# One layer of a diffusion backbone with a routed mixture of experts on eight cores: the identity's load, the first norm's transposes, the zero rows and one expert's weights in another order

## The chip, the cores and the metric

The kernel is one program that runs on all 8 cores of a Trainium2 chip, each core with its own share of the batch and without talking to the others. A core has five engines with instruction streams of their own: TensorE (PE; its weight loads are listed as PEld), VectorE (DVE), ScalarE (ACT), GpSimd (POOL) and SyncE (SP). SyncE, ScalarE and GpSimd also trigger transfers (DMA). In the profile the queue of SyncE's transfers is q1, that of ScalarE's q10, and that of GpSimd's, which alone can cast from float32 to bfloat16 or scatter by an index, is q0. All three are served by the same 16 DMA engines of the core. The metric is the device time of the slowest core in microseconds.

## What is computed

One transformer layer is applied to context tokens (pass 0, four sequences of 256 tokens per core) and to latent tokens (pass 1, 1024 tokens per core). Cut to what this case touches:

```
def _layer(x, mod, ...):
    shift1, scale1, gate1, shift2, scale2, gate2 = [mod[:, i] for i in range(6)]   # mod = silu(cond) @ w_ada + b_ada
    h = _modulate(_rmsnorm(x, norm1_g), shift1, scale1)      # h * (1 + scale) + shift
    z = h @ w_in
    ...                                                      # attention, pooling, gates, w_out
    x = x + gate1 * (merged @ w_out)
    h2 = _modulate(_rmsnorm(x, norm2_g), shift2, scale2)
    x = x + gate2 * _hier_moe(h2)

def _hier_moe(h):        # top-1 of 4 groups, then top-2 of 4 experts in that group
    ...
    hid = silu(t @ expert_w_gate) * (t @ expert_w_up) * gates
    out = hid @ expert_w_down
```

Each of a core's 2048 tokens goes to two of 16 experts.

## The kernel before

The program is written as one list of operations in the order of the work; a small scheduler class deals them out to the five engines in that order and puts a semaphore wait before an operation wherever it reads or overwrites what another engine or a transfer wrote. So the order on every engine is the order in which the lines are written.

**Start.** The weights of both passes go through a ring of five slots of 1 MB (`WRing`, filled by cast transfers from POOL). Its first five units are four column blocks of w_ada, which give shift1 and scale1, and the first block of w_in; making the ring triggers these five. SyncE loads the eight token tiles (`xload`) and constants. The identity matrix (tile `identb`, used by every transpose) is a POOL load written behind the ring. Then come `ada_cols(u)` for u = 0 to 3: 32 small matmuls for each unit into PSUM bank 7, added to the bias into `modT2`; then two operations that form `a1T2` = (1 + scale1) * norm1_g. Only then `run_pass(0)` calls `norm_T`, which does, for each of two blocks of four tiles: sum of squares on ScalarE, `rstd`, scaling of each tile on VectorE into `xn`, 32 transposes on TensorE into four PSUM banks, and an eviction of those banks into `hT` on ScalarE and VectorE in turn, which applies a1T2 and the shift. The projection `qk_M` reads hT.

**From router to experts.** At the end of each pass `out_norm2` computes the second norm and the router. Each token row (1024 bfloat16 values and a few numbers for its gates) is scattered by an indirect transfer from POOL into a table in DRAM, `h2slot`, with 2080 rows for each expert: in pass 1 16 scatters (line 686). Behind an expert's last token there have to be 32 rows of zeros, since experts are later loaded in multiples of 32 rows. Four further indirect transfers (line 700) write them from a zeroed buffer `zt`; each partition writes one row, so one transfer serves four experts: number q serves experts 4q to 4q+3. The row numbers come from `dtab` (built on the host) and the counts `cnt`.

**Experts.** They are taken in the order `ORD`: 0, 4, 8, 12, 1, 5, 9, 13 and so on. `hs_load` loads up to 512 rows of an expert from h2slot with four SyncE transfers into buffers that lie in `hT` (line 1312), waiting for all scatters and all zero rows (`h2keys`). Before the first of them, POOL clears a few columns of each of the seven buffers (`HX`). `T1` transposes the rows, `A_` and `D_` are the gate, up and down matmuls, and the results are scatter-added into the output `y` by POOL (line 1388). The fourth result buffer of every expert is the same one (`screp`), so VectorE waits there for the scatter-add of the expert before. Expert weights come in five buffers: experts 0 and 1 of the order as cast loads from POOL (`L_cast`), all others from a bfloat16 copy in DRAM by ScalarE's queue (`L_bf(i)`, i counts in the order). `L_bf(2)`, the third expert's, is two loads of 2 and 1 MB, written in step 8 of 11 of `out_norm2(1)`; `L_bf(3)` and `L_bf(4)` are written behind the first experts' `hs_load`, and every further one behind the expert whose buffer it takes.

Of the kernel before, what the change touches and what calls it, by code (L numbers as in the profile page):

```python
# [9 lines left out]
AF = mybir.ActivationFunctionType  # L10
# [346 lines left out]
def build_program():  # L357
# [136 lines left out]
    for p in range(2):  # L494
        for u in (0, 1, 2, 3, 6, 4, 5):
            units.append(in_unit(u))
            units += [ada_unit(a) for a in ADA_AT[p].get(u, [])]
        units += tail_units
    W = WRing(S, ring, units)
# [11 lines left out]
    cload(ident[:], ident_d[:, :], 'ident', q='pool')  # L511
# [41 lines left out]

    for u in range(4):
        ada_cols(u)
# [15 lines left out]

    def rms_stat(t0, n):
        S.act(rstd[:, t0:t0 + n], ss[:, t0:t0 + n], AF.Ln, bias=EPS, scale=1.0 / 1024.0)
        S.act(rstd[:, t0:t0 + n], rstd[:, t0:t0 + n], AF.Exp, scale=-0.5)

    def norm_T(aT, shT):
        for blk in range(2):
            banks = [4 * blk + i for i in range(4)]
            for t in range(4):
                tile = blk * 4 + t  # L580
                if t == 0:
                    for t2 in range(4):
                        S.act(KR[:, 8320 + (t2 % 2) * 1024:8320 + (t2 % 2 + 1) * 1024], x1[:, tile + t2, :], AF.Square,
                              accum_out=ss[:, tile + t2:tile + t2 + 1])
                    rms_stat(tile, 4)
                sl = tile % 2
                S.ts('dve', xn[sl][:], x1[:, tile, :], rstd[:, tile:tile + 1], None, ALU.mult, None)
                for c in range(8):
                    bv = PSb[banks[c // 2]].rearrange("p (c t) -> p c t", c=2)
                    S.tr(bv[:, c % 2, t * 128:(t + 1) * 128], xn[sl][:, c * 128:(c + 1) * 128], ident[:])  # L590
            for c in range(8):
                bv = PSb[banks[c // 2]].rearrange("p (c t) -> p c t", c=2)
                dst = hT[:, c, blk * 512:(blk + 1) * 512]
                if c % 2 == 0:
                    S.act(dst, bv[:, c % 2, :], AF.Identity, bias=shT[:, c:c + 1], scale=aT[:, c:c + 1])
                else:
                    S.ts('dve', dst, bv[:, c % 2, :], aT[:, c:c + 1], shT[:, c:c + 1], ALU.mult, ALU.add)
# [1037 lines left out]
```

How the kernel before makes its waits and increments, by code:

```python
        def emit_op(eng, i, v, waited):  # L230
            o = ops[i]
            fn = o['fns'][v] if len(o['fns']) > 1 else o['fns'][0]
            need = {}
            for d in o['deps']:
                s, val, _ = sig[d]
                if val > need.get(s.num, (None, 0))[1]:
                    need[s.num] = (s, val)
            for num in sorted(need):
                s, val = need[num]
                if waited.get(num, 0) < val:
                    eng.wait_ge(s, val)
                    waited[num] = val
            if fn is None:
                assert sig[i] is None, "a left-out operation that signals"
                return
            ins = fn(eng)
            if sig[i] is not None:
                ins.then_inc(sig[i][0], sig[i][2])
# [1 line left out]
        def run_stream(ename, eng):  # L250
# [27 lines left out]
                        arm(n - 1, w)  # L278
                if kind == 'tail':
                    with eng.If_cmp(reg, 0, 'IS_GT'):
                        w2 = dict(waited)
                        for i in body:
                            emit_op(eng, i, 0, w2)
                        if ename == final_wait_eng:
                            for s, v in tail_finals:
                                if w2.get(s.num, 0) < v:
                                    eng.wait_ge(s, v)
                else:
                    arm(len(limits), waited)
            if ename == final_wait_eng:
                for s, v in finals:
                    if waited.get(s.num, 0) < v:
                        eng.wait_ge(s, v)
```

## Time and profile before

| | us |
|---|---|
| median of 3 runs | 1408.43 |
| lowest, highest run | 1401.08, 1410.16 |
| the profiled execution, whole | 1407.04 |
| its slowest core's span (core 4) | 1405.5 |
| the other cores' spans | 1379.4 to 1392.7 |
| TensorE busy on core 4 | 1050.9 (75%) |

A span runs from a core's first instruction to its last. Times in the rows count from the span's start. In a timeline row the first number is the start, the second the busy time; at its end stand, in brackets, how long the engine had stood idle before and what ended that. "POOL", "ACTq" or "SPq" with a DMA operation is the issue of a transfer, not the transfer. "DMA to landing" is the time from that issue until the transfer's semaphore was complete.

### The profile page before, as it was taken

The page shows a single profiled execution, that of the slowest core. Times are in us where ns is not written, and L with a number is a line of the kernel's source. Part 1 is how long each engine was busy: PE and PEld are TensorE (multiplying, and loading weights), DVE is VectorE, ACT ScalarE, POOL GpSimd, SP SyncE. Part 2 cuts the span into 40 slices and gives each one's busy share as a digit, 9 for nine tenths or more (in the row PEclk, how much of TensorE's full clock was granted, in tenths as well). Part 3 has the DMA queues.
Part 4 walks back from the last instruction along what each step waited for, and adds up shares of the span by engine and source line. Part 5 has one row for each costly group of instructions (what it writes and reads, how often), then busy time and mean ns, then how long its engine had stood idle before and what let it go on. Part 6 is the DMA issues. An engine that isn't in the chain of part 4 may idle for free.

```text
span 1405.5 us, 24852 instructions; the slowest of 8 cores (1379.4 to 1405.5 us)
## 1 busy us (share of the span) xinstructions
PE 1050.9 (75%) x7800; PEld 586.5 (42%) x7800; DVE 634.1 (45%) x1414; ACT 617.5 (44%) x988; POOL 532.6 (38%) x449
## 2 busy tenths in 40 slices
PE   0189896699982278698888999998219867868784
PEld 0144343444441233244555664443115445445552
DVE  0155536622286276742223323227616445535554
ACT  2246656632242344447888993224213323333240
POOL 2036322443395398802023124329432213313223
PEclk9999897689996599899999999999559989988998
DMA  9987959977999999999999756789979978879644
GB/s 228 152 112 126 191 127 154 130 151 87 119 171 169 181 202 131 132 123 116 111 112 109 103 90 169 104 120 162 224 243 305 281 167 228 243 199 244 124 88 78
DMA packets 122139, 221.60 MB, mean 158 GB/s; under 512 B 12588, under 2 KB 72012, under 8 KB 121432
## 3 DMA queue, kind: packets, MB, share of 16 engines
q0 software_dynamic: 92480, 127.02, 66.7%
q1 hardware_dynamic: 18408, 48.21, 11.2%
q10 hardware_dynamic: 11056, 44.04, 9.9%
q8 instruction: 89, 1.46, 0.4%
q14 instruction: 106, 0.87, 0.2%
HBM read 273.03 MB, written 89.06 MB: 258 GB/s over the span
## 4 chain that ended last, share of the span: by engine, by line
PE 50%; DMA 13%; issue 12%; DVE 9%; POOL 8%; ACT 5%; POOLq 1%; DVEq 1%; another core or an unknown queue 0%; ACTq 0%; SPq 0%
PE psall L130 28%; PE psall L1351 8%; PE psall L128 6%; DMA y<-screp,effi 5%; POOL ACC L153 4%; PE psall L1377 4%; PE psall L133 4%; DMA ring<-w_ada 3%; DMA X<-x 3%; ACT PL L150 2%; DVE PL L153 1%; POOL PL L153 1%; DVE PL L163 1%; POOL X L153 1%; DVE ACC L153 1%
## 5 line engine op out<-in xcount | busy, mean ns | idle before, releaser
L150 ACT ACTIVATE PL<-psall 128x1024 bf16<-128x1024 f32 x224 | 211.5, 1058 | 22.0 <-PE psall L130 21.5
L130 PE MATMUL psall<-ring,hT 128*128 128x512 bf16 x768 | 181.6, 387 | 0.0
L128 PE MATMUL psall<-X,PL 128*128 128x129 bf16 x1792 | 151.7, 229 | 20.9 <-DVE ACC L163 9.5
L130 PE MATMUL psall<-hT,ring 128*128 128x512 bf16 x640 | 150.0, 389 | 0.8 <-ACT ACC L173 0.8
L1388 POOL DMA_INDIRECT y<-PL,effi x32 | 47.5, 1485 | 257.1 <-DVE PL L1383 148.8
L128 PEld LDWEIGHTS psall<-X,PL 128*128 128x128 bf16 x1792 | 108.8, 101 | 75.6 <-issue 73.3
L153 DVE TENSOR_TENSOR PL<-psall,PL 128x512 f32<-128x512 f32 x64 | 44.0, 691 | 142.5 <-PE psall L130 135.7
L130 PEld LDWEIGHTS psall<-ring,hT 128*128 128x128 bf16 x768 | 73.9, 99 | 80.1 <-issue 5.1
L130 PE MATMUL psall<-ACC,KR 64*128 64x256 bf16 x896 | 93.4, 285 | 12.5 <-ACT PL L150 8.3
L150 ACT ACTIVATE PL<-psall,cpkb 128x512 bf16<-128x512 f32 x64 | 43.5, 687 | 132.4 <-PE psall L130 132.4
L130 PEld LDWEIGHTS psall<-hT,ring 128*128 128x128 bf16 x640 | 63.7, 100 | 79.2 <-issue 8.3
L153 POOL TENSOR_TENSOR ACC<-PL 128x512 bf16<-128x512 f32 x32 | 40.4, 1263 | 112.7 <-DVE PL L153 112.7
L1356 DVE TENSOR_TENSOR xst<-psall,xn 128x256 bf16<-128x256 f32 (+2 forms) x64 | 32.4, 507 | 101.2 <-PE psall L1351 51.2
L169 DVE RECIPROCAL rz<-psall 128x4 f32<-128x4 f32 x64 | 11.4, 179 | 134.7 <-PE psall L128 134.7
L150 ACT ACTIVATE KR<-X 128x1024 bf16<-128x1024 f32 x32 | 33.7, 1057 | 84.1 <-POOL X L153 42.0
L133 PE MATMUL psall<-identb,hT 128*128 128x128 bf16 x512 | 44.9, 236 | 34.0 <-DMA hT<-h2slot 32.8
L173 ACT COPY ring<-psall 128x1024 bf16<-128x1024 bf16 x32 | 32.2, 1012 | 73.4 <-PE psall L133 73.4
L173 ACT COPY ACC<-psall 128x512 bf16<-128x512 bf16 (+2 forms) x56 | 36.1, 647 | 60.3 <-PE psall L133 58.4
L133 PEld LDWEIGHTS psall<-identb,hT 128*128 128x128 bf16 x512 | 43.3, 149 | 42.5 <-issue 36.4
L130 PE MATMUL psall<-ring,ACC 128*128 128x512 bf16 x256 | 60.7, 395 | 0.0
L173 ACT COPY X<-psall 128x1024 bf16<-128x1024 bf16 (+1 forms) x40 | 37.1, 927 | 53.6 <-PE psall L133 43.6
L130 PE MATMUL psall<-ACC,ring 128*128 128x512 bf16 x256 | 60.5, 379 | 0.0
(198 smaller groups left out, 1973.9 us busy)
## 6 DMA issues: line engine op xcount, KB each, us to landing
X<-x SPq DMA_DIRECT2D x32, 512.0 KB, 15.8
ring<-w_in POOLq DMA_DIRECT2D x14, 1024.0 KB, 37.9
ewb<-ew_gate POOLq DMA_DIRECT2D x14, 1024.0 KB, 34.5
ewb<-ew_up POOLq DMA_DIRECT2D x14, 1024.0 KB, 32.2
ewb<-ew_down POOLq DMA_DIRECT2D x28, 512.0 KB, 28.1
ring<-w_ada POOLq DMA_DIRECT2D x12, 1024.0 KB, 37.3
ACC<-ewb ACTq DMA_DIRECT2D x5, 2048.0 KB, 22.0
X<-ewb ACTq DMA_DIRECT2D x3, 3072.0 KB, 22.2
```

The lines of the kernel that those rows point to most:

```text
L128: return self.add('pe', lambda e: e.matmul(out, lhsT, rhs, start=start, stop=stop, skip_group_check=True), [lhsT, rhs], [out])
L130: return self.add('pe', lambda e: e.matmul(out, lhsT, rhs, start=start, stop=stop), [lhsT, rhs], [out])
L133: return self.add('pe', lambda e: e.transpose(out, in_, ident), [in_, ident], [out])
L150: return self.add('act', lambda e: e.activation(out, in_, func, **kw), ins, outs)
L153: return self.add(eng, lambda e: e.tensor_tensor(out, in0, in1, op), [in0, in1], [out])
L163: return self.add('dve', lambda e: e.scalar_tensor_tensor(out, in0, scalar, in1, op0, op1), ins, [out])
L169: return self.add('dve', lambda e: e.reciprocal(out, in_), [in_], [out])
L173: return self.add('act', lambda e: e.copy(out, in_), [in_], [out])
L1351: addv('pe', [(lambda e, nt=nt, lt=lt, kc=kc, bank=bank: e.matmul(PS[bank][:, 0:128 * nt], lt, hsT[:, kc, 0:128 * nt], start=kc == 0, stop ...
L1356: addv('dve', [(lambda e, nt=nt: e.tensor_tensor(hid[:, f, 0:128 * nt], PS[2 + f % 2][:, 0:128 * nt], sil[f % 2][:, 0:128 * nt], ALU.mult) ...
L1377: return lambda e: e.matmul(o_, lt, rh, start=f == 0, stop=f == 3)
L1388: return lambda e: e.indirect_dma_start(out=y[:, :], out_offset=bass.IndirectOffsetOnAxis(ap=effi[0:n, sc:sc + 1].bitcast(U32), axis=0), i ...
```

## The change

1. The load of the identity is written ahead of the ring.
2. `norm_T` is split into `norm_pre(blk)` (squares, rstd, scaling, transposes) and `norm_ev(blk, ...)` (eviction into hT). `norm_pre(0)` of pass 0 is written ahead of the four `ada_cols`; the rest keeps its order, in pass 1 all of it.
3. The zero-row transfers are dealt out differently: number q now serves the experts e with e % 4 == q. The first, which serves experts 0, 4, 8 and 12, signals on a semaphore of its own, the three others on another; `hs_load` of an expert waits for the first, or for the three, instead of for all four.
4. `L_bf(2)` moves from step 8 of `out_norm2(1)` to behind the `hs_load` of the second expert, ahead of `L_bf(3)`.

```
+    S.dma('pool', ident[:], ident_d[:, :], 'ident')
     W = WRing(S, ring, units)
...
     cload(CPB[:], cpk_b[:, :], 'cpkb')
-    cload(ident[:], ident_d[:, :], 'ident', q='pool')
...
+    def norm_pre(blk):
+        banks = [4 * blk + i for i in range(4)]
+        for t in range(4):
+            tile = blk * 4 + t
+            if t == 0:
+                for t2 in range(4):
+                    S.act(KR[:, 8320 + (t2 % 2) * 1024:8320 + (t2 % 2 + 1) * 1024], x1[:, tile + t2, :], AF.Square,
+                          accum_out=ss[:, tile + t2:tile + t2 + 1])
+                rms_stat(tile, 4)
+            sl = tile % 2
+            S.ts('dve', xn[sl][:], x1[:, tile, :], rstd[:, tile:tile + 1], None, ALU.mult, None)
+            for c in range(8):
+                bv = PSb[banks[c // 2]].rearrange("p (c t) -> p c t", c=2)
+                S.tr(bv[:, c % 2, t * 128:(t + 1) * 128], xn[sl][:, c * 128:(c + 1) * 128], ident[:])
+
+    def norm_ev(blk, aT, shT):
+        for c in range(8):
+            bv = PSb[4 * blk + c // 2].rearrange("p (c t) -> p c t", c=2)
+            dst = hT[:, c, blk * 512:(blk + 1) * 512]
+            if c % 2 == 0:
+                S.act(dst, bv[:, c % 2, :], AF.Identity, bias=shT[:, c:c + 1], scale=aT[:, c:c + 1])
+            else:
+                S.ts('dve', dst, bv[:, c % 2, :], aT[:, c:c + 1], shT[:, c:c + 1], ALU.mult, ALU.add)
+
+    norm_pre(0)
     for u in range(4):
         ada_cols(u)
...
-            S.tt('dve', zc, cnt[:].rearrange("p (q k) -> p q k", q=4), bc(dtab[:, 89:93], [128, 4, 4]), ALU.mult)
+            S.tt('dve', zc, cnt[:].rearrange("p (k q) -> p q k", k=4), bc(dtab[:, 89:93], [128, 4, 4]), ALU.mult)
...
-                    in_=zt, in_offset=None)), [zidx[:, q:q + 1], zt], (), (), [('h2z', q)], dma='zf')
+                    in_=zt, in_offset=None)), [zidx[:, q:q + 1], zt], (), (), [('h2z', q)], dma='zf' if q == 0 else 'zg')
...
-            if p == 1 and s_ == 8:
-                L_bf(2)
...
-        norm_T(a1T2[:, :, p], modT2[:, 0:8, p])
+        for blk in range(2):
+            if p == 1 or blk == 1:
+                norm_pre(blk)
+            norm_ev(blk, a1T2[:, :, p], modT2[:, 0:8, p])
...
-        h2keys += [('h2z', q) for q in range(5)]
+        h2keys.append(('h2z', 4))
+        hz = [('h2z', q) for q in range(4)]
...
-                      (), [HI[b]], h2keys, dma=('hs', b))
+                      (), [HI[b]], h2keys + (hz[0:1] if s.e % 4 == 0 else hz[1:4]), dma=('hs', b))
...
         hs_load(srcs[1])
+        L_bf(2)
         L_bf(3)
...
-    dtab[:, 85:89] = 2080.0 * (4 * np.arange(4)[None, :] + quarter) + (part - 32 * quarter)
+    dtab[:, 85:89] = 2080.0 * (np.arange(4)[None, :] + 4 * quarter) + (part - 32 * quarter)
```

On POOL, at the very start of the program (`ring` is the weight ring, `identb` the identity), the order before and after differs so:

```order
 L305 UNCONDITIONAL_BRANCH
+L183 DMA identb<-ident 128x128
 L183 DMA ring<-w_ada 128x8x512 x4
 L183 DMA ring<-w_in 128x8x512
-L183 DMA identb<-ident 128x128
 L183 DMA poolw<-pool_w 128x4x128
 L183 DMA rw<-router_w 128x8x20
```

The identity's load moves past the five weight units.

On TensorE at the start, the matmuls with `scT` are those of the four `ada_cols`, those with `xn` the transposes of the first norm, and those with `ring,hT` the projection:

```order
 L313 UNCONDITIONAL_BRANCH
+L133 MATMUL psall<-identb,xn 128x128 x32
 L130 MATMUL psall<-scT,ring 128x2 x128
-L133 MATMUL psall<-identb,xn 128x128 x64
+L133 MATMUL psall<-identb,xn 128x128 x32
 L130 MATMUL psall<-ring,hT 128x512 x32
 L133 MATMUL psall<-identb,ACC 128x128 x4
```

The transposes of the first block move ahead of all modulation matmuls; those of the second stay where they were.

On ScalarE, from the end of `out_norm2(1)` to the first expert (the copies `hT<-psall` are those of the second norm, `cnti` is the load of the experts' counts into registers, the copies `ring<-psall` belong to expert 0's transposes; `ewb` is the bfloat16 copy of the weights):

```order
-L173 COPY hT<-psall 128x8x128
-L183 DMA ACC<-ewb 128x4x2048
-L183 DMA ring<-ewb 128x2x2048
-L173 COPY hT<-psall 128x8x128
+L173 COPY hT<-psall 128x8x128 x2
 L150 ACTIVATE PL<-PL 128x16
 L150 ACTIVATE PL<-PL 128x4
 L121 TENSOR_LOAD cnti x17
 L173 COPY ring<-psall 128x8x128 x4
+L183 DMA ACC<-ewb 128x4x2048
+L183 DMA ring<-ewb 128x2x2048
 L183 DMA X<-ewb 128x6x2048
```

The two loads of the third expert's weights move behind the copies of expert 0's transposes.

## Rows read from the trace of the kernel before

**Rows 1.** Spans of the cores: span, mean granted TensorE clock.

```profile
core 4: 1405.5 us, clock 0.896
```

**Rows 2.** Chain of waits, 0 to 90 us: start, length, what.

```profile
4.50 47.18 DMA ring<-w_ada
...
52.81 6.11 another core or an unknown queue
```

**Rows 3.** Timeline of core 4, 0 to 75 us.

```profile
6.67 0.56 POOL L183 DMA_DIRECT2D identb<-ident  x1
...
17.67 0.20 ACT L150 ACTIVATE rstd<-rstd 128x4 f32<-128x4 f32 x1
...
53.19 0.24 DVE L163 SCALAR_TENSOR_TENSOR a1T<-modT,cpka 128x8 f32<-128x8 f32 x2
...
59.06 1.86 PE L133 MATMUL psall<-identb,xn 128*128 128x128 bf16 x16 [6.25 <-DMA identb<-ident]
...
62.47 2.79 ACT L150 ACTIVATE hT<-psall,modT,a1T 128x512 bf16<-128x512 bf16 x4 [44.59 <-PE psall L133]
...
74.83 7.07 PE L130 MATMUL psall<-ring,hT 128*128 128x512 bf16 x32
```

**Rows 4.** The identity's load, from issue to landing.

```profile
DMA to landing us min/median/max: 52.3/52.3/52.3
```

**Rows 5.** Timeline of core 4, 1000 to 1088 us.

```profile
1000.53 0.39 ACTq L183 DMA_DIRECT2D ACC<-ewb  x1
1001.01 0.82 ACTq L183 DMA_DIRECT2D ring<-ewb  x1
...
1026.92 1.67 POOL L686 DMA_INDIRECT h2slot<-KR,s12i  x1 [0.30 <-issue]
1028.89 0.97 POOL L700 DMA_INDIRECT h2slot<-screp,zidx  x1 [0.30 <-issue]
...
1033.67 0.34 POOL L177 MEMSET hT<- 128x8 f32 x7
1042.12 0.33 SPq L1312 DMA_DIRECT2D hT<-h2slot  x1
...
1050.59 0.37 ACTq L183 DMA_DIRECT2D X<-ewb  x1
...
1051.47 5.01 PE L1351 MATMUL psall<-ring 128*128 128x256 bf16 x32 [1.38 <-ACT ring L173]
...
1087.17 5.36 PE L1351 MATMUL psall<-ring,ACC 128*128 128x384 bf16 x32 [0.93 <-issue]
```

**Rows 6.** SyncE's own waits, 990 to 1060 us: total, times, longest.

```profile
SPq L241 <- POOL hT L177: 9.2, 1, 9.2
...
SPq L241 <- DMA h2slot<-KR,s12i: 5.1, 4, 1.4
SPq L241 <- DMA h2slot<-screp,zidx: 2.7, 1, 2.7
```

**Rows 7.** All waits of engines for a transfer, 75 to 430 us: total, times, longest.

```profile
POOL ACC L153 <- DMA nk<-ACC: 0.2, 1, 0.2
```

**Rows 8.** Busy tenths of the DMA engines, 300 to 460 us in 40 slices.

```profile
DMA  9600399900399996299999999999999999999999
```

**Rows 9.** DMA queues, 1000 to 1026 us: packets, MB, share of 16 engines.

```profile
q0 software_dynamic: 750, 2.15, 50.8%
q10 hardware_dynamic: 683, 2.73, 36.6%
```

**Rows 10.** Scatter-adds of line 1388 (indirect writes), from issue to landing.

```profile
DMA to landing us min/median/max: 3.9/11.9/18.0
```

**Rows 11.** Weight loads of ScalarE's queue, 1000 to 1100 us, from issue to landing.

```profile
DMA to landing us min/median/max: 15.7/27.1/29.4
```

**Rows 12.** Waits for the scatter-add of `screp`, 1051 to 1406 us.

```profile
DVE screp L1340 <- DMA y<-screp,effi: 30.1, 8, 7.6
```

**Rows 13.** Busy tenths of the DMA engines, 1060 to 1140 us in 40 slices.

```profile
DMA  9999999999998999998999989999999961000899
```

More of the change, by code:

```diff
@@ L552, in ada_gate, with rms_stat @@
         store(0, gb[:, c0:c0 + 512])
+    def rms_stat(t0, n):
+        S.act(rstd[:, t0:t0 + n], ss[:, t0:t0 + n], AF.Ln, bias=EPS, scale=1.0 / 1024.0)
+        S.act(rstd[:, t0:t0 + n], rstd[:, t0:t0 + n], AF.Exp, scale=-0.5)
+    def norm_pre(blk):
[21 more added lines that the diff above has]
+    norm_pre(0)
     for u in range(4):
@@ L570, in late_consts @@
         S.ts('dve', lam_s[:, 5:6], lam_s[:, 4:5], LAMBDA_INIT, -1.0, ALU.add, ALU.mult)
[L572 to L597, printed above, removed]
     def bc(ap, shape):
```

## Prediction

> **What bounds the kernel now.** I read the spans of the cores first. The time is that of the slowest core, and this is core 4 with 1405.5 us [rows 1]; the profiled execution took 1407.04 us in all, 1.4 us below the median of the runs (1408.43). All sums go against 1407.0. Next came the chain of waits. Over the whole span it is mostly TensorE (50%), so what matters here are the two places where TensorE stands still for a transfer and the chain goes through that transfer.
>
> The first is the start. The chain lies on the four w_ada units until 51.7 us and then for 6.11 us on something that it can't name [rows 2]. The timeline names it: the first transposes of the first norm begin at 59.06 after 6.25 us of waiting for the identity [rows 3], which was queued on POOL at 6.67 behind five weight units and took 52.3 us to land [rows 3, 4]. The modulation that the norm needs (a1T) had begun at 53.19, and the statistics (rstd) were done at 17.9. So neither input of the norm was late, only the identity.
>
> The second is the way from the router to the first expert. POOL issues 16 scatters and then the four zero-row scatters (first at 1028.89; the seven small memsets behind the last one begin at 1033.67), but SyncE sends the first load of expert 0 only at 1042.12, and TensorE's first expert matmul is at 1051.47 [rows 5]. SyncE's own waits tell in which order things came: the memsets last waited for until about 1034.1, then 5.1 us for the token scatters, then 2.7 us for the zero rows [rows 6]. 1034.1 + 5.1 + 2.7 = 1041.9, which is where the load goes out.
>
> **Term 1, identity and early transposes.** Loaded first, the identity waits behind nothing. The 32 transposes of block 0 need it, rstd (17.9 us) and the four scaled tiles; 16 of them took 1.86 us [rows 3], so even at one tile after the other they fit between 18 and about 24 us, where TensorE and VectorE wait for w_ada anyway (the chain's 47 us [rows 2]). If that cover were gone, they would cost their 3.7 us. Block 0's eviction into hT then waits for a1T alone. It starts at about 53.45 instead of 62.47 [rows 3]: 9.0 us. From that eviction to the first projection matmul (74.83) the instructions and their order are the same as before, 12.4 us. Against it stands the identity's own issue on POOL, 0.56 us, which now lies ahead of all w_ada units [rows 3]. Gain between 8.4 (all of that issue counts) and 9.0; I take 8.5. The first w_in unit is ahead of the identity in the old queue and so landed by 59.0, while the projection would begin at 66.3: that cover holds with 7 us to spare. If it failed, the projection would wait up to those 7 us.
>
> Does this survive 1300 us? Between 75 and 430 us all engines together waited 0.2 us for a transfer [rows 7], so the stage is paced by the engines, and the DMA engines drain completely several times (zeros at 308 to 316 and 332 to 340 us, in slices of 4 us) [rows 8]. A queue that runs empty carries no lateness on from an absolute time. So everything behind shifts as a block. Bounds 0 and 8.5; I take 8.5 by these rows.
>
> **Term 2, zero rows.** Expert 0 (and the next three in order) now waits only for the first of the four scatters. If the queue is as full as before, the token scatters still hold SyncE until 1039.2 and only the 2.7 us go [rows 6]. That is the lower bound. The upper bound is set by POOL: the memsets of the load buffers stay behind all four scatters, so the load can't go out before 1034.1. 1042.1 - 1034.1 = 8.0 us.
>
> **Term 3, third expert's weights.** What lies between the two bounds is the queue, and this is where the weights of the third expert in order come in. Their two loads (3 MB) were triggered at 1000.53 and 1001.01 [rows 5]. In 1000 to 1026 us their queue (q10) had 36.6% of the DMA time, 0.366 x 26 = 9.5 us of all 16 engines, beside 50.8% for the software queue that carries the cast weights of experts 0 and 1 and the scatters behind them [rows 9]. The last scatter (1026.92) landed at about 1039.2, 12.3 us later, while the shortest landing of any indirect write here is 3.9 us [rows 6, 10]. That is 8.4 us of backlog, and 9.5 us of traffic goes. So I expect the scatters to land about as issued: the last at 1026.92 + 1.67 (its long issue) + 3.9 = 1032.5, the first zero rows at 1028.89 + 3.9 = 1032.8, both before the memset bound. I take 7.5 of the 8.0 us, since the first expert loads then share the engines with the other three zero scatters.
>
> The loads are not gone. They now follow expert 0's four transposes and copies on ACT. There they cost 0.39 + 0.82 us of triggers [rows 5], ahead of the first SiLU; the cover is TensorE's first 32 expert matmuls, 5.01 us long [rows 5]. The third expert's matmuls began at 1087.17, so by this shift at 1079.7; the loads would be triggered near 1043 (the fourth expert's went out at 1050.59 [rows 5], less 7.5) and land after 15.7 to 29.4 us, as all loads of that queue did in 1000 to 1100 [rows 11], so by 1073 at the latest. What they do to others is dearer: 9.5 us of DMA time moves into the first experts, where VectorE waits eight times, 30.1 us in all, for the scatter-add of a buffer [rows 12]. Before, the DMA engines were full there until about 1124 and nearly idle for 8 us after 1126 [rows 13] (slices of 2 us). The moved traffic finds most of its room in that hole, and as the engines were full before it too, the scatter-adds see the same contention, only for part of one more expert. Bounds: 0 and 9.5 us lost; I take 1.0. The Trainium skill (DMA: Bandwidth & Descriptors, Issuing engines are not separate DMA queues) speaks against the change here: transfers of all queues end up on the same 16 engines and interleave, so nothing is won by having them sent elsewhere. By the page alone the 9.5 us come back and the sum is 1400.5; the rows show a hole in the DMA's time that the page can't know of, and I go by them.
>
> Sum: 1407.0 - 8.5 - 7.5 + 1.0 = **1392.0 us**. Reordering the zero rows' table and the two new functions by themselves add no instruction, and pass 1's norm keeps its order.
>
> **Rivals.**
> *The queue stays full* (term 2 at its lower bound): if the casts and not the 3 MB set the pace of the software queue, 2.7 us instead of 7.5, and no price in term 3 to speak of: 1407.0 - 8.5 - 2.7 = 1395.8. For it: casts were slow at the start too, where the five units of 1 MB ahead of the identity took until 59 us [rows 4]. Against it: the 36.6% [rows 9].
> *The 3 MB come back* in the experts (term 3 at 9.5): 1400.5. For it: 30.1 us of waits for scatter-adds on the chain [rows 12]. Against it: the hole in the DMA's time [rows 13].
> *The start's gain is lost* where pass 1 loads its tokens, since the DMA engines are full from 368 us on [rows 8]: 1392.0 + 8.5 = 1400.5. Against it: they start empty there, and what fills them is issued by the shifted stages.
> *Slower:* the third expert waits for its weights. Their landing would have to take more than 1079.7 - 1043 = 36.7 us to be felt and 36.7 + 15.0 = 51.7 us before the kernel is slower than it was; at 60 us it would be 1392.0 + 23.3 = 1415. The longest is 29.4 [rows 11], so this is unlikely.
> *More than the sum:* an execution of the kernel before varied from 1401.08 to 1410.16, so scatter-adds can also fall better, 6 us under the best sum (1407.0 - 9.0 - 8.0 = 1390.0): 1384.
>
> **How the numbers follow.** Forecast, 1388 to 1396: 0.55. Queue stays full: 0.17. The 3 MB come back: 0.10. Start's gain lost: 0.07. More than the sum: 0.06. Slower: 0.05. The range 1384 to 1405 holds the forecast, the first three rivals with the spread of runs, and the best case; left out are the slower case and the edges. A measurement can tell about 1% from no change, and 1% under the median is 1394.3. Of the forecast's 0.55 about 0.45 lies under it, of the full queue's 0.17 about 0.05, and all 0.06 of the best case: faster 0.56, slower 0.04, the same 0.40. The case is close to that edge.
>
> **What the changed profile would show.** Term 1: transposes near 19 to 24 us, the first hT eviction at 53.5 to 54.2, the first projection matmul near 66.3, and pass 1 beginning 8 to 9 us earlier. Term 2: the first expert load less than a microsecond after the memsets, SyncE waiting for neither kind of scatter, and the scatters landing after 4 to 6 us instead of 9 to 12. Term 3: the third expert's matmuls without a wait for weights, VectorE's waits for scatter-adds still near 30 us. The prediction is wrong if the eviction starts later than 56 us, if token scatters still land 10 us after issue, or if those waits grow to 40 us.

## The result and the profile after

| | before | after |
|---|---|---|
| median of 16 runs each (us) | 1409.06 | 1402.61 |
| ratio | | 0.9941, 95% interval 0.9915 to 0.9967 |
| the profiled execution, whole | 1407.04 | 1400.76 |
| span of core 4 in it | 1405.5 | 1399.1 |

The change takes 0.6% off. The forecast was 1392.0 us, 1.1% off, with most of its chance on "faster by over 1%". The direction was right and the time lies in the range, but the size was not: of the 15.0 us only some 6 to 8 came (6.5 between these medians, 8.0 ± 1.0 in a later series). Executions in which a die ran at a visibly lower granted clock, or that lay over 1.5% above the fastest of their kernel, stand in the medians, but not in the ratios and mean spans.

The spans of the cores, of after. As in [rows 1], core 4 is the last:

```profile
core 4: 1399.1 us, clock 0.882
```

The start, in the chain of waits of after (core 4, 0 to 70 us; start, length, what), and then in its timeline:

```profile
1.59 0.75 POOL identb L183
...
5.02 48.11 DMA ring<-w_ada
...
54.63 0.18 DVE a1T L163
```

```profile
18.47 1.87 PE L133 MATMUL psall<-identb,xn 128*128 128x128 bf16 x16 [18.47 <-DVE xn L158]
20.56 1.52 PE L133 MATMUL psall<-identb,xn 128*128 128x128 bf16 x16 [0.22 <-DVE xn L158]
...
53.26 0.99 PE L130 MATMUL psall<-scT,ring 128*128 128x2 bf16 x32 [5.86 <-DMA ring<-w_ada]
...
67.30 8.10 PE L130 MATMUL psall<-ring,hT 128*128 128x512 bf16 x32
```

```profile
54.95 2.79 ACT L150 ACTIVATE hT<-psall,modT,a1T 128x512 bf16<-128x512 bf16 x4 [37.66 <-DVE a1T L163]
```

The transposes have left the chain, and the 6.11 us without a name [rows 2] are gone. The first eviction into hT, at 54.95, now waits for a1T alone. The projection starts at 67.30, against 74.83 [rows 3]: 7.5 us earlier. But the last w_ada unit is later than it was: its matmuls now begin at 53.26, where a1T itself had begun at 53.19.

From the router to the first expert, in the timelines of GpSimd and SyncE in after (core 4), and SyncE's waits from 990 to 1060 us (total, times, longest):

```profile
1019.09 0.97 POOL L688 DMA_INDIRECT h2slot<-KR,s12i  x1 [0.30 <-issue]
1020.36 1.34 POOL L702 DMA_INDIRECT h2slot<-screp,zidx  x1 [0.30 <-issue]
...
1028.57 0.10 POOL L177 MEMSET hT<- 128x8 f32 x1 [0.60 <-issue]
```

```profile
1028.87 0.33 SPq L1316 DMA_DIRECT2D hT<-h2slot  x1
```

```profile
SPq L241 <- POOL hT L177: 1.1, 1, 1.1
```

SyncE waits neither for token scatters nor for zero rows any more (5.1 and 2.7 us in [rows 6]). The last four token scatters landed 2.7 to 4.9 us after their issue (cores 0 to 3 of after), where it had been 9.3 to 13.5 (cores 4 to 7 of before; landings are recorded for half of the cores). From the last token scatter's issue to the first expert load it is 9.8 us, where [rows 5] had 15.2. The first expert starts at 1036.94, 14.5 us earlier than in [rows 5]. On this core nearly the whole forecast is there at this point. As a mean over the eight cores expert 0 starts 8.1 us earlier (1037.7, before 1045.8), mainly since pass 1 took some 3 us longer in this execution (e1_start shows why this is not the change's doing).

From here on experts are counted by their place in the order, from 0: the third expert, whose weights were moved, is expert 2, and expert 4 is the fifth. The weights of one expert are 3 MB (more exactly 3.15 million bytes).

Here is where the gain goes, ScalarE and then TensorE in after (core 4), and the granted clock (the column after POOL's) in three stretches:

```profile
1035.64 0.39 ACTq L183 DMA_DIRECT2D ACC<-ewb  x1
...
1036.12 1.14 ACTq L183 DMA_DIRECT2D ring<-ewb  x1
1037.68 0.86 ACTq L183 DMA_DIRECT2D X<-ewb  x1
1039.06 5.60 ACTq L183 DMA_DIRECT2D KR<-ewb  x1
1045.09 1.28 ACT L1358 ACT_TABLE_LOAD   x1 [8.40 <-issue]
1046.38 0.66 ACT L1358 ACTIVATE xn<-psall 128x256 bf16<-128x256 f32 x2
```

```profile
1036.94 3.65 PE L1355 MATMUL psall<-ring 128*128 128x256 bf16 x32 [1.46 <-ACT ring L173]
...
1046.91 3.57 PE L1355 MATMUL psall<-ring 128*128 128x256 bf16 x16 [5.83 <-ACT xn L1358]
...
1051.13 2.54 PE L1355 MATMUL psall<-ring 128*128 128x256 bf16 x16
...
1059.85 2.76 PE L1355 MATMUL psall<-X,ACC 128*128 128x384 bf16 x16 [0.46 <-issue]
```

```profile
1036.00:1041.00 5.00, 4.06 (x40) 3.69 (x40) 0.00 (x0) 0.69 (x1) 0.00 (x0) 1.00 0.65 197
1041.00:1047.00 6.00, 0.17 (x3) 0.12 (x2) 0.00 (x0) 1.90 (x4) 0.00 (x0) 0.88 0.98 277
1047.00:1052.00 5.00, 5.00 (x29) 3.79 (x29) 3.70 (x6) 1.90 (x4) 0.00 (x0) 0.50 1.03 323
```

In before, the same trigger and the first matmul of expert 1 (core 4):

```profile
1051.49 0.40 ACTq L183 DMA_DIRECT2D KR<-ewb  x1
```

```profile
1067.67 5.36 PE L1351 MATMUL psall<-X,ACC 128*128 128x384 bf16 x32 [0.46 <-issue]
```

The fourth weight load (KR, expert 4's) holds ScalarE for 5.60 us in the act of issuing it. Before, the same trigger took 0.40 us. The first SiLU stands behind it in ScalarE's program, so TensorE stands idle for 5.83 us, and then runs at a granted clock of 0.50 (the 1.2 GHz level), so that 16 matmuls take 3.57 us. Expert 0 lasts 22.9 us here (1036.94 to 1059.85), before 16.2 (1051.47 [rows 5] to 1067.67). Core 4 has one of the two longest stands: in expert 0 TensorE waits up to 5.9 us for the SiLU on five cores, and not over 1.5 us at a time on the three others. As a mean over the eight cores the fourth trigger takes 4.86 us (3.06 to 6.92), before 0.56, and expert 0 takes 21.7 us, before 17.7.

### The profile page after: what moved, and what is told of

Its sections match the earlier page's. It is cut to its first block, busy times and chain, and to the rows that moved or that the text cites. A ratio compares the mean times of both kernels' runs of the same rounds, so it can differ in the third digit from the quotient of the medians.

```text
span 1399.1 us, 24851 instructions; the slowest of 8 cores (1378.6 to 1399.1 us)
## 1 busy us (share of the span) xinstructions
PE 1052.8 (75%) x7800; PEld 588.9 (42%) x7800; DVE 634.1 (45%) x1414; ACT 617.4 (44%) x988; POOL 532.3 (38%) x449
## 4 chain that ended last, share of the span: by engine, by line
PE 53%; issue 12%; DMA 10%; POOL 9%; DVE 9%; ACT 4%; ACTq 1%; POOLq 1%; DVEq 0%; SPq 0%
PE psall L130 30%; PE psall L1355 8%; PE psall L128 7%; PE psall L1381 4%; POOL ACC L153 4%; PE psall L133 4%; DMA ring<-w_ada 3%; DMA y<-screp,effi 3%; DMA X<-x 3%; POOL PL L153 2%; ACT PL L150 2%; DVE PL L153 1%; POOL X L153 1%; DVE PL L163 1%; DMA y<-X 1%
## 5 line engine op out<-in xcount | busy, mean ns | idle before, releaser
L128 PE MATMUL psall<-X,PL 128*128 128x129 bf16 x1792 | 152.4, 230 | 17.6 <-DVE ACC L163 9.7
L130 PE MATMUL psall<-ACC,KR 64*128 64x256 bf16 x896 | 93.7, 287 | 12.5 <-issue 6.3
L133 PEld LDWEIGHTS psall<-identb,hT 128*128 128x128 bf16 x512 | 44.0, 150 | 36.5 <-issue 30.1
## 6 DMA issues: line engine op xcount, KB each, us to landing
X<-x SPq DMA_DIRECT2D x32, 512.0 KB, 17.3
ewb<-ew_gate POOLq DMA_DIRECT2D x14, 1024.0 KB, 33.6
```

Of the source, the lines that this page charges most:

```text
L128: return self.add('pe', lambda e: e.matmul(out, lhsT, rhs, start=start, stop=stop, skip_group_check=True), [lhsT, rhs], [out])
L130: return self.add('pe', lambda e: e.matmul(out, lhsT, rhs, start=start, stop=stop), [lhsT, rhs], [out])
L133: return self.add('pe', lambda e: e.transpose(out, in_, ident), [in_, ident], [out])
```

## The experiments

Three theories stood at the start. **A**: ScalarE's own issue queue is the loss. A trigger that finds too much outstanding holds the engine, and the start's gain survives. **B**: the moved 3 MB come back as contention, above all in the scatter-adds (the prediction's rival). **C**: pass 1 swallows the start's gain (the recorded texts also call it the first pass).

Two measures are used beside the ratio. The time is that of the slowest of eight cores, and which one is slowest changes from run to run; the mean span over the cores is steadier. So the "mean span" below is that mean, averaged over the runs, with its standard error; a difference is taken to the kernel before in the same series on the same chip (1394.1 ± 0.5, 1393.0 ± 1.1 and 1394.9 ± 0.5 us in the three series). For after itself no spans of before were kept in its series, so its own mean span stands in brackets. The other columns are from the traces, each a mean over the eight cores of one execution: from the last token scatter's issue to the first expert matmul; expert 0's length; and the "hold", the time that all weight triggers on ScalarE took beyond 0.37 us each, from 990 us to the end. Single executions differ: the traced one of before has a mean span of 1387.7 us, 6 us under the mean of its runs. So only stages are compared between traces, never whole spans.

| kernel | mean span to before | scatter to expert 0 | expert 0 | hold |
|---|---|---|---|---|
| before | 0 | 22.3 | 17.7 | 0.6 |
| after | (1387.1 us) | 17.4 | 21.7 | 6.6 |
| e12_again (after, once more) | -8.0 ± 1.0 | 18.4 | 20.8 | 7.5 |
| e1_start | -7.6 ± 0.8 | 22.9 | 17.3 | 0.7 |
| e2_keep2 | -10.6 ± 0.6 | 21.7 | 17.3 | 0.6 |
| e3_early2 | -6.6 ± 0.6 | 23.6 | 17.8 | 0.3 |
| e4_small2 | -10.9 (one run) | 16.9 | 17.5 | 0.8 |
| e5_later34 | -13.0 ± 1.4 | 18.4 | 17.7 | 1.2 |
| e6_only4 | +4.9 ± 1.6 | 17.1 | 21.2 | 7.0 |
| e7_ident2 | -9.7 ± 1.3 | 17.5 | 21.2 | 7.8 |
| e8_sp4 | -3.3 ± 1.7 | 18.0 | 17.3 | 1.0 |
| e9_both | -11.9 ± 1.2 | 18.3 | 17.7 | 1.3 |
| e10_fourth | -6.6 ± 1.2 | 17.8 | 17.8 | 8.9 |
| e11_no3 | -11.2 ± 0.9 | 17.8 | 17.6 | 1.5 |

**The parts one by one.** e1_start has only the start (identity and early transposes): the old zero rows and the old place of `L_bf(2)` are back. Its edit, without the lines of the zero rows:

```
...
+            if p == 1 and s_ == 8:
+                L_bf(2)
...
         hs_load(srcs[1])
-        L_bf(2)
```

> Only the identity's earlier load and the first norm's early transposes; zero rows and the third expert's weights as before. Theory A (the start's gain survives; what the changed kernel lost it lost on ScalarE's queue at the first expert): first projection matmul near 67.3 instead of 74.8 us, the end of pass 1 (the load of the zero row into DRAM) about 7 us earlier on the mean of the cores, ratio near 0.995. Theory C (pass 1 eats the start's gain, since the DMA engines are full there): the same 7.5 us at the projection, but only about 3 to 4 us left at the end of pass 1 and a ratio near 0.998.

Measured: ratio 0.9946 (0.9918 to 0.9975), mean span 7.6 us below before. The start's gain in the trace is 7.5 us at the projection and 7.4 us at the zero row's load at the end of pass 1 (936.9, before 944.3), as A had it, and it reaches the end of the kernel. From the projection of pass 1 to that load it is 457 to 467 us in all traces (means over the cores), 457.3 before and 465.1 in e6_only4, which starts as before does; so the 460.4 of after lie within the spread, and C has nothing for it. The change's net gain is no more than that of its parts 1 and 2.

e2_keep2 is after with `L_bf(2)` alone back at step 8.

> The changed kernel with the third expert's weights back at step 8 of the second norm. Theory A: ScalarE issues two loads ahead of the first SiLU, each in 0.4 to 1.2 us, TensorE does not stand still in expert 0, expert 0 takes the 16 to 18 us it took before (22.9 on core 4 of the changed kernel); the first expert load is held by the scatters, 8 to 10 us after the last scatter's issue plus 2 us instead of right behind the memsets. Ratio to the kernel before 0.992 to 0.995, so no slower than the changed kernel. Theory B (the moved 3 MB come back as contention for the scatter-adds): expert 0 to 2 shorter, too, but by less than 2 us, and the loss spread over experts 1 to 3.

Measured: ratio 0.9921 (0.9893 to 0.9949). By the mean span it is 2.6 to 3.6 us faster than the two series of after; the intervals of the ratios overlap. So what the zero rows bring, moving the third expert's weights takes back. ScalarE and TensorE in the timeline of e2_keep2 (core 4):

```profile
1035.50 0.37 ACTq L183 DMA_DIRECT2D X<-ewb  x1
1036.40 1.14 ACTq L183 DMA_DIRECT2D KR<-ewb  x1
```

```profile
1036.61 5.21 PE L1357 MATMUL psall<-ring 128*128 128x256 bf16 x32 [1.60 <-ACT ring L173]
...
1042.15 1.91 PE L1357 MATMUL psall<-ring 128*128 128x256 bf16 x16
...
1052.48 2.76 PE L1357 MATMUL psall<-X,ACC 128*128 128x384 bf16 x16 [0.46 <-issue]
```

The same KR trigger takes 1.14 us with only 3 MB issued just before it, and expert 0 takes 15.9 us. Against it the 7.0 us more of after add up: 5.83 idle, 1.7 + 0.6 in the two slow groups of 16 matmuls and 0.4 in a slow group of transposes, less 1.6 by which after's first 32 ran faster.

e6_only4 is before with nothing but `L_bf(2)` moved.

> The kernel before with the third expert's weights moved and nothing else. The prediction's second term said that these 3 MB in the way of the zero rows are most of the 7.5 us. By theory A: the time from the last token scatter to the first expert matmul falls by 1 to 5 us against 22.3 us before (as a mean over the cores), the fourth weight trigger takes 3 to 7 us and the first expert 21 to 22 us (17.7 before), and the mean span averaged over the runs comes to 1393 to 1398 against 1394.1 before (ratio 0.999 to 1.003). By the prediction as it stood: 1388 to 1391 (ratio 0.995 to 0.998), no trigger that holds.

Measured: ratio 1.010 (1.002 to 1.018), mean span 4.9 us above before. The prediction as it stood (1388 to 1391) is excluded; the span is at the upper end of A's, the ratio above it. The trace shows both halves: the stretch from the scatters to expert 0 shrinks by 5.2 us without any new order of the zero rows, and expert 0 is 3.5 us longer. These two would leave the kernel 1.7 us faster; where the other 6 to 7 us are lost is open. ScalarE and TensorE in its timeline (core 4):

```profile
1054.23 2.35 ACTq L183 DMA_DIRECT2D ring<-ewb  x1
...
1057.89 4.57 ACTq L183 DMA_DIRECT2D KR<-ewb  x1
```

```profile
1064.70 2.82 PE L1349 MATMUL psall<-ring 128*128 128x256 bf16 x16 [3.73 <-ACT xn L1352]
```

The second trigger took 2.35 us with only 2 MB ahead of it. Triggers of 1.3 to 2.6 us with 2 to 3 MB ahead stand in most of the traces (29 in all); what lengthens them is open.

**Amount, place and engine of the load.** e4_small2 loads 1 MB of the third expert's 3 MB and leaves the rest of its weights out, so that its result and its span say nothing. The four triggers stay where they are.

```
...
+            if i == 2:
+                dv, sv = dv[:, 0:1, :], sv[:, 0:1, :]
...
```

> The changed kernel, but the third expert's two loads bring only one of four and one of two slabs (1 MB instead of 3 MB; the rest of that expert's weights is left out). All four triggers stand. If ScalarE is held by the amount that waits in its queue, the fourth trigger falls from 3 to 7 us to below 2; if it is held by the number of triggers, it stays at 3 to 7 us.

Measured, in the trace: the fourth trigger was not held (0.38 to 0.62 us on all cores). It is the amount in front of the fourth trigger, not that it is the fourth in a row: 3 + 3 MB hold it, 1 + 3 MB don't.

e3_early2 puts `L_bf(2)` ahead of expert 0's transposes, where it waits for the first zero rows.

```
...
         hs_load(srcs[0])
+        L_bf(2, hz[0:1])
...
         hs_load(srcs[1])
-        L_bf(2)
```

> The changed kernel, but the third expert's loads stand ahead of expert 0's transposes on ScalarE and wait for the first zero rows, so they are issued together with expert 0's first row loads, some 8 us ahead of the fourth and fifth experts' weights. Theory A (ScalarE was held by the fourth trigger because the loads ahead of it had not moved yet): that trigger takes under 1.5 us, expert 0 takes 16 to 18 us, and the kernel gains 5 us over the changed one: ratio 0.989 to 0.991. Theory B (contention): the bytes are the same, the ratio stays at 0.994.

Measured: ratio 0.9954 (0.9930 to 0.9977). No hold, and still no gain; theory A's number (0.989 to 0.991) was missed. ScalarE, SyncE and TensorE in its timeline (core 4):

```profile
1024.06 0.39 ACTq L183 DMA_DIRECT2D ACC<-ewb  x1
...
1024.54 0.47 ACTq L183 DMA_DIRECT2D ring<-ewb  x1
```

```profile
1027.71 0.33 SPq L1316 DMA_DIRECT2D hT<-h2slot  x1
```

```profile
1036.83 3.60 PE L133 MATMUL psall<-identb,hT 128*128 128x128 bf16 x32 [31.96 <-DMA hT<-h2slot]
```

The expert's token rows are issued at 1027.71 and TensorE has them at 1036.83, 9.1 us later; in after it is 2.8 us (1028.87 to 1031.70). As means over the cores it is 15.4 us from the first load to the first expert matmul, in after 8.5. The 3 MB, issued 3 us ahead, share the engines with the small loads that everything waits for. So the moved load was well placed behind the token rows. What was wrong is what it is followed by.

e8_sp4 lets SyncE issue expert 4's load instead of ScalarE.

```
...
-        L_bf(4)
+        L_bf(4, 'sp')
```

> The changed kernel with one edit: expert 4's weight load, the fourth trigger, is issued by SyncE and not by ScalarE. The same bytes move at nearly the same time. Theory A: the trigger on SyncE holds nothing that is waited for in the first expert, since SyncE's next load is for expert 2; the first expert takes 17 to 18 us (21.7 in the changed kernel), and the mean span averaged over the runs falls from 1387.1 us to 1382 to 1385 (ratio 0.990 to 0.9935). Theory B (traffic): first expert's stall goes, but mean span 1386 to 1388.5, since as much traffic runs. If SyncE's trigger takes 3 to 7 us as ScalarE's did, the hold hangs on what is outstanding on the rings that both engines feed; if it takes under 1.5 us, on what one engine has outstanding.

Measured: ratio 1.0002 (0.9949 to 1.0056). Both theories missed it, and the reason is new. SyncE and TensorE in the timeline of core 4, then ScalarE and SyncE on core 7:

```profile
1037.84 0.39 SPq L183 DMA_DIRECT2D KR<-ewb  x1
1038.52 2.55 SPq L1316 DMA_DIRECT2D hT<-h2slot  x3
```

```profile
1071.73 1.04 PE L133 MATMUL psall<-identb,hT 128*128 128x128 bf16 x8 [12.82 <-DMA hT<-h2slot]
```

```profile
1062.14 0.77 ACTq L183 DMA_DIRECT2D X<-ewb  x1
```

```profile
1062.44 0.40 SPq L183 DMA_DIRECT2D KR<-ewb  x1
```

SyncE's trigger takes 0.39 us and expert 0 is back at 17.3 us. By itself that shows little, since on seven cores SyncE's trigger went out ahead of ScalarE's third one (X). On core 7 it came behind it: all 6.3 MB of experts 2 and 3 stood in ScalarE's queue, and SyncE issued its 3 MB in 0.40 us. On the seven other cores X is the test: it found 3.1 MB in its own queue and 3.1 MB in SyncE's, and took 0.37 to 2.34 us, where 6.3 MB in its own queue held a trigger for 3.1 to 6.9 us in after. So the hold depends on what one engine has outstanding, not on what all have. But SyncE's next small loads, expert 2's token rows, issued right behind the 3 MB from 1038.52 on, are ready only at 1071.73; expert 1 lasts 34.7 us on core 4 (19.5 before), 32.2 us as a mean over the cores (22.0 before). Behind 3 MB on its own queue a small load waited for all of it: on the four cores for which the landing of the 3 MB is recorded, TensorE got the rows 4.7 to 6.5 us after it. e2_keep2 and after, with the same 3 MB on ScalarE's queue, show no such wait. This agrees with the Trainium skill (DMA: Bandwidth & Descriptors, Queues, rings and completion order): SyncE and ScalarE each own a row of rings, and on each DMA engine the descriptors of a ring are taken in their order.

**What takes the hold away.** e5_later34 keeps the whole change and puts the later loads back by one expert.

```
         L_bf(2)
-        L_bf(3)
-        L_bf(4)
...
+                if i == 0 and f == 1:
...
+                    L_bf(3)
...
-            if i + NB < 16:
-                L_bf(i + NB)
+            if i + NB - 1 < 16:
+                L_bf(i + NB - 1)
```

> The changed kernel with the later weight loads put one expert back: expert 2's two triggers stay ahead of the first SiLU, expert 3's goes behind the second SiLU, expert 4's to the end of expert 0, and so on. Theory A (the fourth trigger in a row holds ScalarE because too much is already outstanding): no trigger takes over 1.5 us, the first expert takes 17 to 18 us as a mean over the cores (21.7 in the changed kernel, 17.3 with the moved weights back at their old place), and the mean span, averaged over the runs, falls from the changed kernel's 1387.1 us to 1382 to 1384.5 (ratio to before 0.990 to 0.993). Theory B (the moved 3 MB lengthen the experts as traffic, whoever waits for the trigger): the first expert gets shorter, but the mean span stays at 1386 to 1388. A third outcome, expert 3 or 4 waiting for its weights, would show as an idle TensorE ahead of their first matmuls and a span over 1388.

Measured: ratio 0.9897 (0.9841 to 0.9953), mean span 13.0 us below before. ScalarE and TensorE in its timeline (core 4):

```profile
1034.54 0.39 ACTq L183 DMA_DIRECT2D ACC<-ewb  x1
...
1040.55 0.37 ACTq L183 DMA_DIRECT2D X<-ewb  x1
...
1048.10 0.37 ACTq L183 DMA_DIRECT2D KR<-ewb  x1
```

```profile
1035.79 3.65 PE L1355 MATMUL psall<-ring 128*128 128x256 bf16 x32 [1.42 <-ACT ring L173]
...
1050.69 2.76 PE L1355 MATMUL psall<-X,ACC 128*128 128x384 bf16 x16 [0.46 <-issue]
```

All 3 MB still move into the experts, and no expert waits for its weights. So B falls: with the same bytes moved, the kernel has most of the 15 us that were forecast (13.0; e9_both and e11_no3, which load in the same order, have 11.9 and 11.2). VectorE's waits for scatter-adds (30.1 us on core 4 in [rows 12]) speak against B too. Here are those of core 4 in after, in e12_again (the same program) and in e5_later34:

```profile
DVE screp L1344 <- DMA y<-screp,effi: 20.1, 9, 6.4
```

```profile
DVE screp L1344 <- DMA y<-screp,effi: 30.0, 8, 7.7
```

```profile
DVE screp L1344 <- DMA y<-screp,effi: 23.1, 9, 6.4
```

They differ by 10 us between two executions of one program. As means over the cores they are 33.2 us in before, 33.6 in after, 39.2 in e12_again and 32.6 in e5_later34: what the moved 3 MB add to them is less than one program differs from itself. But they stay a large wait, and they don't say how long a kernel takes.

e10_fourth changes only the fourth trigger (behind the second SiLU of expert 0) and leaves the loads behind it.

```
         L_bf(3)
-        L_bf(4)
...
+                if i == 0 and f == 1:
...
+                    L_bf(4)
...
```

> The changed kernel with one edit: the fourth trigger (expert 4's weights) goes behind the second SiLU of expert 0, some 8 us later; every other load stays. Theory A in its narrow form (only the burst of four at the start hurts): no trigger over 1.5 us in the first expert, that expert 17 to 18 us, mean span 10 to 13 us below before's (ratio 0.990 to 0.993). If instead what is outstanding stays too much, the hold only moves: the fourth trigger, or the next ones at the ends of experts 0 and 1, take 2 to 8 us, the sum of the holds per core stays over 4 us, and the mean span is 6 to 9 us below before's.

Measured: ratio 0.9956 (0.9925 to 0.9987), and A's narrow form is wrong. Expert 0 is free (17.8 us), but the sum of holds is the largest of all: they move to the two triggers at the end of expert 1. ScalarE and TensorE in its timeline (core 4):

```profile
1058.30 0.37 ACTq L183 DMA_DIRECT2D KR<-ewb  x1
...
1088.01 13.59 ACTq L183 DMA_DIRECT2D mixT<-ewb  x1
```

```profile
1103.96 4.15 PE L1355 MATMUL psall<-ring,ACC 128*128 128x384 bf16 x16 [9.32 <-ACT xn L1358]
```

Running four experts' loads ahead of their use is not enough for a hold: before and e2_keep2 do so too, but there never more than 3.7 and 3.8 MB stood ahead of a trigger. With expert 2's 3 MB moved behind the router, the same distance leaves the queue fuller. e5_later34 runs three ahead and has at most 4.2 MB.

What counts can be read from the packets of ScalarE's queue in all traces but e4_small2's. The 51 triggers that took 2.7 us or longer began with 5.1 to 6.3 MB of earlier loads still to move and ended with 4.1 to 5.2 MB of these left; with less than 5.0 MB ahead no trigger took over 2.6 us, and with more than 5.4 MB none took under 1.9.

**The rest.** e11_no3 is e5_later34 without the new order of the zero rows.

> The kernel with the later loads one expert back, without the reordered zero rows (the four zero-row scatters on one semaphore again, and every expert load waiting for all of them): the start, the moved third weights and the later loads alone. If the zero rows' order is worth something of its own: last token scatter to first expert matmul 19 to 22 us as a mean over the cores (18.4 with the order), mean span 9 to 11 us below before's. If the moved weights alone clear that stretch: 17 to 18.5 us, mean span 12 to 14 us below before's (ratio 0.988 to 0.991).

Measured: ratio 0.9897 (0.9861 to 0.9934), and the stretch to expert 0 is as short as with the order (17.8 us). Once the 3 MB are out of the way, the zero rows' order brings nothing that can be measured (13.0 ± 1.4 us with it, 11.2 ± 0.9 without). By itself it brought e2_keep2 3.0 ± 0.7 us over e1_start, only 1.2 of which lie in that stretch; where the rest arises is open.

e7_ident2 issues the identity behind the first w_ada unit, e9_both does so in e5_later34.

> The changed kernel with the identity issued by GpSimd behind the first modulation unit's weights, not ahead of them. In the changed kernel the first of these units' matmuls begins at 30.9 us as a mean over the cores (27.0 before), the fourth at 53.1 (52.0), the projection at 67.3. If it is the identity's place ahead of the weights that delays them: first unit 27 to 29, fourth 51.9 to 52.4, projection 66.0 to 66.5, and the early transposes still in the shadow of the weights. If the delay comes from what the early transposes read and write: first unit still near 31, projection 67 to 67.6. Mean span averaged over the runs 1386 to 1387.5 either way, which five rounds will barely tell apart; the trace decides.

> Later loads one expert back, as in the kernel before this one in that series, and the identity issued behind the first modulation unit's weights. No trigger holds ScalarE over 2 us; projection at 66.0 to 66.9 us as a mean over the cores; mean span 12 to 16 us below before's (ratio 0.987 to 0.991). If it is no better than 0.990 to 0.992, the identity's place gives nothing that can be measured.

Measured: 0.9922 (0.9874 to 0.9970) and 0.9920 (0.9891 to 0.9948). The first rows of TensorE in e7_ident2's timeline (core 4):

```profile
30.06 1.86 PE L133 MATMUL psall<-identb,xn 128*128 128x128 bf16 x16 [30.06 <-DMA identb<-ident]
...
33.81 1.04 PE L130 MATMUL psall<-scT,ring 128*128 128x2 bf16 x32
```

One unit of 1 MB ahead of it delays the identity to 30 us. The first unit's matmuls now queue behind the transposes (33.9 us as a mean over the cores, against my 27 to 29), the projection comes at 66.7, 0.6 us before that of after: neither of the two outcomes that were named. The 0.6 us say little, since e5_later34 and e8_sp4, which start as after does, have 66.6 and 66.7. e9_both comes just outside what was expected (projection 67.0, 11.9 us below before) and is not faster than e5_later34, so nothing of it can be measured in the time. Why the fourth w_ada unit lands 1.2 us later than before in after is left open.

e12_again is after once more, beside the last three.

> The changed kernel once more, beside the kernel before and the three below on one chip. Expected: mean span averaged over the runs 6 to 8 us below before's (ratio 0.992 to 0.996), ScalarE held by weight triggers for 6 to 8 us per core beyond 0.37 us each, and the end of the first pass near 936 to 938 us as a mean over the cores; if it comes at 940 to 941 again, the first pass is lengthened by the change itself and theory C (the start's gain lost in the first pass) has a point.

Measured: 0.9940 (0.9917 to 0.9963), the same as the first time. The hold is back with 7.5 us. The zero row's load that ends pass 1 comes at 939.1 us, between the two figures named and 5.2 us earlier than before, which by the spread above says nothing for C.

## Why the prediction was wrong in size

**Term 1 (8.5 us): right in its mechanism, 0.9 us too large and outside its bounds.** 7.5 us in the trace, 7.6 ± 0.8 in the time. The first eviction into hT came at 54.95 and not at 53.45, since the w_ada units landed later; the named bounds (8.4 to 9.0) counted the identity's issue but no change in when the weights land. That it survives 1300 us was right.

**Term 2 (7.5 us): right in its mechanism, too large.** The backlog of 8.4 us did go with the 3 MB: SyncE waits for no scatter, and the load follows 0.3 us behind the last memset. The step that was mis-sized is the sum on core 4 alone. There the stretch to the first load shrank by 5.4 us (15.2 to 9.8), since the last memsets trailed to 1028.57; over eight cores it shrank by 4.5 (13.35 to 8.9), and to the first matmul by 4.9. Core 4 had the longest such stretch (11.5 to 15.2 us over the cores) and was taken for all. And what the prediction gave to the two edits together belongs to the moved load: e6_only4 and e11_no3 have it without the zero rows' order.

**Term 3 (1.0 us lost): the step that failed.** It read: "There they cost 0.39 + 0.82 us of triggers [rows 5], ahead of the first SiLU; the cover is TensorE's first 32 expert matmuls, 5.01 us long". The moved triggers cost 0.39 + 1.14, about as said. But the price was taken from triggers in an empty queue, and nothing was said of the two triggers that stood behind them. From the first to the end of the fourth it is 9.0 us on ScalarE (1035.64 to 1044.66). The cover, 3.65 us here, was used up, TensorE stood, and its clock fell. So the term was not 1.0 us lost but 4.0 (expert 0, 17.7 to 21.7). Sum by the measured terms: 7.6 + 4.9 - 4.0 = 8.5 us, against 8.0 ± 1.0 in the time. Of the 6.5 us that are missing from the 15.0, term 3 has 3.0, term 2 2.6 and term 1 0.9. Without the hold it would be 7.6 + 4.9 = 12.5, and the three kernels without it measured 11.2 to 13.0. The terms 2 and 3 are stages of single traces (e12_again has 3.9 and 3.1), so that the sum's close fit is in part luck.

**The rivals.** The measured time is close to the 1400.5 us of "the 3 MB come back", and to what the Trainium skill (DMA: Bandwidth & Descriptors, Issuing engines are not separate DMA queues) would make of it. It came by another way: not as traffic on the shared engines but as the issuing engine's own time. The same section of the Trainium skill calls that time "usually small relative to the DMA itself"; the rows bear this out for the 0.40 us of the trigger in before, and not for the 3 to 7 us (once 13.6) of a trigger that has over 5 MB before it. No rival had this mechanism. "Third expert waits for its weights" and "start's gain lost" did not happen.

**What would have shown it.** The bound for term 3 was built on what the moved bytes do to others. The question missed was what is queued on ScalarE behind the moved triggers, and whether the trace before has a case with as much outstanding. It has none: never more than two loads of 3 MB were issued so close together, at most 3.7 MB stood ahead of a trigger, and the longest trigger seen was 1.17 us, over all cores. A price outside what the trace shows deserved a bound up to the time that an earlier load takes to drain. None of the signs that were named for a wrong prediction came (the eviction starts before 56 us, the last token scatters land within 5 us, the waits for scatter-adds on core 4 stay under 40), because none of them looked at ScalarE.

## What to carry over

A DMA trigger is cheap only as long as its engine has little outstanding (here, less than 5.0 MB ahead of a trigger cost at most 2.6 us and mostly 0.4, over 5.4 MB cost 2 to 14): before moving a load, list the other loads that the same engine issues next, add up the megabytes that stand ahead of the last one, and look at what computation is queued behind the last trigger. Large loads should stand on a queue on which no small, urgent load follows, and behind those urgent loads in time. And a stretch that is to be shortened should be measured over all cores, because one core's profile can hold the longest case of it.

## What the runs showed of the hardware

- With three loads of 3 MB issued within 4 us on ScalarE, the last trigger held the engine for 3.1 to 6.9 us in after; with 1 + 3 + 3 MB, 0.4 to 0.6. In after it let go when the queue had moved 1.4 to 1.8 MB of the 6.3 MB ahead of it; in e10_fourth a load of 1 MB was held for 13.6 us, from 6.2 to 4.1 MB ahead. So what decided in these traces is what stood ahead of the load, with the edge near 5 MB, and not the load's own size. What the queue counts (bytes, descriptors, its fullest ring) wasn't tried.
- The hold belongs to one engine's queue: on core 7 of e8_sp4 SyncE issued 3 MB in 0.40 us while 6.3 MB stood in ScalarE's queue, and on the other cores ScalarE issued 3 MB in 0.37 to 2.34 us with 3.1 MB ahead in its own queue and 3.1 MB in SyncE's.
- On one queue a small load behind 3 MB waited some 33 us (issued from 1038.52, used at 1071.73), on two queues it was only slowed (2.8 us with the 3 MB issued behind it, 9.1 us with them 3 us ahead).
- TensorE's granted clock was 1.00 before it stood still for 5.83 us, 0.88 in that stretch and 0.50 in the 5 us behind it, with TensorE fully busy. The slow stretch cost another 2.7 us (1.7 + 0.6 + 0.4, against the same groups in e2_keep2), so a wait of 5.8 us cost 8.5. Expert 0 as a whole is only 7.0 us longer than in e2_keep2, because its first 32 matmuls ran at 1.00 in after (3.65 us) and mostly at 0.50 in e2_keep2 (5.21 us).
